# The first gather of the expert stage in two parts, with the first halves of experts 0 and 1 multiplied between them

### What does this kernel compute?

```python
gsel = argmax(softmax(hf @ wg + bg))                  # one of 4 groups
p_top, e_loc = top_k(softmax(le[gsel]), 2)            # two of its 8 experts
def expert_block(xb, e):                              # 32 experts, weights 1024x512, 1024x512, 512x1024
    return (silu(xb @ w1[e]) * (xb @ w3[e])) @ w2[e]
```

### Which lines change?

The product of the first gather is cut in two. TensorE now multiplies all of P[0]'s half, the first of the four blocks of P[1]'s half, then the first halves (c = 0 to 3) of expert 0 and of expert 1, then the other three blocks, then the second halves (c = 4 to 7) of both. `turn(0)`, which stood in the middle of expert 1, comes after all of this, and `gather(1)` after that, as before ahead of expert 2. The list `turns` is written to match: the places of items (0, 0) and (1, 0) are given back before those of (0, 1) and (1, 1). The programs of the other engines are the same, but for the numbers of two places that the planner now gives the other way round.

```diff
-    turns = []
-    for x in range(NE):
+    turns = [(0, 0), (1, 0), (0, 1), (1, 1)]
+    for x in range(2, NE):
         turns += [(x, 0), (x, 1)]
...
+        def first_gather(n, qs):
+            if n == 0:
+                e.wait_ge(oh_set, 3)
+                e.wait_ge(h2n, 4)
+            for q in qs:
+                c = 4 * n + q
+                m = acc(e, P[n][:, 128 * q:128 * q + 128], [(xn[:, i, 128 * c:128 * c + 128], OH[0][:, i, :]) for i in range(4)])
+            if qs[-1] == 3:
+                m.then_inc(ga_mm, 1)
+
+        def first_up(x, h):
+            i = item_of[x, h]
+            w13 = slot_at(i, 0, 4096).rearrange("p (w c n) -> p w c n", w=2, c=4)
+            e.wait_ge(ga_xt, h + 1)
+            e.wait_ge(slot_in[where[i]], landed[i])
+            for c in range(4 * h, 4 * h + 4):
+                xt = XT[0][:, c, 64 * x:64 * x + 64]
+                mm(e, P[2 + x][64:128, :], xt, w13[:, 0, c % 4, :], c == 0, c == 7)
+                m = mm(e, P[2 + x][0:64, :], xt, w13[:, 1, c % 4, :], c == 0, c == 7)
+            m.then_inc((up_half, up_mm)[h], 1)
...
-        gather(0)
-        for x in range(NE):
+        first_gather(0, (0, 1, 2, 3))
+        first_gather(1, (0,))
+        first_up(0, 0)
+        first_up(1, 0)
+        first_gather(1, (1, 2, 3))
+        first_up(0, 1)
+        first_up(1, 1)
+        turn(0)
+        gather(1)
+        for x in range(2, NE):
...
-            if x >= 2:
-                e.wait_ge(up_hg, x - 1)
+            e.wait_ge(up_hg, x - 1)
...
-                if c == 4 and 1 <= x < NE - 1:
+                if c == 4 and x < NE - 1:
                     turn(x - 1)
...
-            if x == 1:
-                gather(1)
```

More of the change, by code:

```diff
@@ L925, in gather @@
             e.wait_ge(oh_set, 3 * p + 3)
-            if p == 0:
-                e.wait_ge(h2n, 4)
             for n in range(2):
-                if p:
-                    e.wait_ge(ga_xt, 2 * p - 1 + n)
+                e.wait_ge(ga_xt, 2 * p - 1 + n)
                 for q in range(4):
@@ L1023, in tensor @@
                 ctx_cols(4 * (x - 25))
-            if x == 1:
-                gather(1)
-            if 2 <= x < NE - 2 and x % 2 == 0:
+            if x < NE - 2 and x % 2 == 0:
                 if x > 2:
```

### What does the profiler show before the change?

The page is one execution under the profiler, slowest core; times in us unless marked ns, Lnnn a source line. Parts: engine busy times, 40 slices in busy tenths (PEclk is TensorE's granted clock), DMA queues, the critical chain, the costliest instruction groups (busy, mean ns, idle before and its releaser), DMA issues.

```text
span 1456.9 us, 15855 instructions
## 1 busy us (share of the span) xinstructions
PE 1406.6 (97%) x6412; PEld 848.0 (58%) x6412; DVE 598.4 (41%) x1083; ACT 422.0 (29%) x729; POOL 59.1 (4%) x113
## 2 busy tenths in 40 slices
PE   6999999799999999999899999999999999999998
PEld 5777775575433333333333544555457888888887
DVE  5325556735343343334333535376144223224324
ACT  4225766622100100101100322366144222223222
POOL 0001110000210010010000001000000000000000
PEclk9999999999999999999999999999999999999999
DMA  9531117537999999999999711100014223223201
GB/s 354 230 143 58 58 70 321 218 116 296 375 425 424 423 423 427 424 424 423 424 426 425 280 58 58 58 1 1 0 64 168 76 98 116 86 87 116 87 1 58
DMA packets 30003, 303.00 MB, mean 208 GB/s; under 512 B 4204, under 2 KB 4204, under 8 KB 8169
## 3 DMA queue, kind: packets, MB, share of 16 engines
q1 hardware_dynamic: 27224, 297.64, 50.5%
q0 software_dynamic: 2272, 3.52, 0.7%
q10 hardware_dynamic: 432, 0.81, 0.2%
HBM read 301.55 MB, written 4.24 MB: 210 GB/s over the span
## 4 chain that ended last, share of the span: by engine, by line
PE 88%; DMA 5%; DVE 4%; ACT 2%; issue 1%; DVEq 0%; SPq 0%; POOL 0%; ACTq 0%
PE ps L58 83%; DMA ring<-in_w 5%; PE ps L1264 2%; PE ps L987 1%; PE ps L943 1%; DVE TMP L2110 1%; DMA X<-in_x 1%; PE ps L674 0%; PE ps L856 0%; PE ps L902 0%; DVE UL L1894 0%; DVE TMP L2113 0%; DVE B L2173 0%; DVE B L1973 0%; PE ps L1279 0%
## 5 line engine op out<-in xcount | busy, mean ns | idle before, releaser
L58 PE MATMUL ps<-ring,B 128*64 128x512 f32 (+2 forms) x688 | 175.1, 589 | 3.8 <-DVE B L2173 2.5
L58 PE MATMUL ps<-XH,WH 128*128 128x512 f32 (+1 forms) x368 | 140.9, 383 | 1.3 <-DVE XL L1894 0.7
L58 PE MATMUL ps<-XL,WH 128*128 128x512 f32 (+1 forms) x368 | 139.8, 380 | 0.0
L58 PE MATMUL ps<-XH,WL 128*128 128x512 f32 (+1 forms) x368 | 139.7, 380 | 0.0
L58 PE MATMUL ps<-B 128*64 128x512 f32 (+5 forms) x408 | 111.3, 561 | 0.2 <-DMA B<-in_w 0.2
L58 PEld LDWEIGHTS ps<-ring,B 128*64 128x64 f32 (+1 forms) x688 | 55.7, 142 | 93.9 <-issue 88.2
L1607 ACT ACTIVATE TMP<-ps 64x512 f32<-64x512 f32 x32 | 19.0, 594 | 305.4 <-PE ps L58 304.6
L2229 DVE TENSOR_TENSOR X<-ps,X 128x512 f32<-128x512 f32 x112 | 72.2, 686 | 63.5 <-PE ps L58 63.5
L58 PE MATMUL ps<-ring,TMP 128*64 128x512 f32 x336 | 75.2, 593 | 4.3 <-DMA ring<-in_w 4.3
L58 PEld LDWEIGHTS ps<-XH,WH 128*128 128x128 f32 x368 | 69.1, 188 | 16.2 <-DVE XL L1894 1.9
L58 PEld LDWEIGHTS ps<-XH,WL 128*128 128x128 f32 x368 | 69.2, 188 | 13.2
(11 more groups left out here) (335 smaller groups left out, 2302.5 us busy)
## 6 DMA issues: line engine op xcount, KB each, us to landing
ring<-in_w SPq DMA_DIRECT2D x57, 2048.0 KB, 26.2
B<-in_w SPq DMA_DIRECT2D x21, 2048.0 KB, 28.1
ring<-in_w_ada SPq DMA_DIRECT2D x12, 2048.0 KB, 9.1
MORE<-in_w SPq DMA_DIRECT2D x11, 2048.0 KB
TO<-in_w SPq DMA_DIRECT2D x7, 2048.0 KB, 17.6
ring<-in_w_gu SPq DMA_DIRECT2D x7, 2048.0 KB, 8.0
ring<-in_w_in SPq DMA_DIRECT2D x6, 2048.0 KB, 12.3
MORE<-in_w_gu SPq DMA_DIRECT2D x4, 2048.0 KB
```

Of the source, the lines that this page charges most:

```text
L58: return e.matmul(o, l, r, start=first, stop=last, skip_group_check=True)
```

### How fast was the old version?

| | |
|---|---|
| time, median of 3 runs | 1459.45 us (1459.26 to 1461.88) |
| profiled execution, its own time | 1458.61 us |
| its span, first to last instruction | 1456.9 us |
| TensorE busy | 1406.6 us, 97% of the span |
| VectorE busy | 598.4 us, 41% |
| ScalarE busy | 422.0 us, 29% |
| mean granted TensorE clock | 0.998 |
| moved by the DMA engines | 303.00 MB, mean 208 GB/s |

### Faster or slower?

About level: a run takes 0.49% more time than it did.

The changed kernel takes 1467.01 us (median of 6 runs, 1463.63 to 1470.05) against 1459.88 us (6 runs, 1459.26 to 1461.88): 7.1 us slower, ratio 1.0049 with a 95% interval of 1.0038 to 1.0060. The profiled execution took 1467.21 us, with a span of 1465.5 and a mean granted clock of 0.996.

The account below looks back on a forecast made before the run. The weight stream was taken as the clock from some 390 to 805 us, hanging on the fifth issue. Late routing 5.0 plus clock fall 1.6 gave +6.6 us, predicted 1466.0, range 1462.8 to 1468.8.

Parts of the forecast that it names:

- What bounds the stage: Expert stage: the weight stream is the clock from some 390 to 805 us, and time hangs on the fifth issue.
- (a): First halves of experts 0 and 1 moved ahead: first two load issues 3.5 us earlier each, worth 0 alone.
- (b): VectorE's second copy of the first gather waits, holding the routing, first Silu, HG and one_hot(1) back 7.04 us.
- (c): TensorE ahead of gather(1): idle 3.5 and 1.55 us, so gather(1) and the fifth issue come 5.0 us later.
- (d): TensorE's clock falls to 0.50 after idling, costing +1.6 us in gather(1), bounds 0 and 3.2.
- The first rival: Late routing, but no fall of the clock or one over before gather(1): +5.0, 1464.4; chance 0.17.
- (e): POOL's table writes and the table's read back move by 7.04 us; price taken as 0.
- (f): Order of giving back: second and third place change roles, last two down weights' places come out crossed; price 0.
- The sum: Fifth issue: 5.0 + 1.6 = +6.6 us, all reaching the end; 1466.0 on the median's scale.

Follow-up runs that it names:

- down products ahead: Changed kernel with VectorE's second copy behind the routing, plus down products of experts 0 and 1 inside the second gather: 1460.89 us against 1459.74, ratio 1.0009.
- gaps filled exactly: Changed kernel plus unread products: four ahead of turn(0), one behind it, one behind gather(1): 1466.05 us against 1459.22, ratio 1.0045.
- delay at expert 12: Kernel before plus 6 unread products (5.3 us) at the start of expert 12: 1460.67 us against 1459.74, ratio 1.0004.
- the two kernels with filled gaps: Changed kernel plus unread products around turn(0), in two sizings, gaps filled short and gaps filled exactly: 1467.57 and 1466.05 us.
- old turns: Changed kernel with the list turns of before, so the second load waits for the end of expert 0: 1467.00 us against 1459.05, ratio 1.0061.
- routing ahead: Changed kernel with VectorE's second copy of the first gather moved behind the instruction that ends the routing: 1459.02 us against 1459.05, ratio 1.0007.
- gaps filled short: Changed kernel plus three unread products ahead of turn(0) and one behind it: 1467.57 us against 1459.74, ratio 1.0046.
- delay ahead of the fifth issue: Kernel before plus 12 unread products (10.57 us) ahead of gather(1): 1471.53 us against 1459.05, ratio 1.0088.

### Why was the prediction right?

**What bounds the stage** was right for this change: with the order of the later places as it is, the fifth issue moves the end. Delays ahead of it reach the end, 5.3 us at expert 12 do not, and 7 us on the second load do not. It is no rule for other orders: with the down products ahead the tenth issue took its place.

**(a) The early first halves.** Forecast 3.5 us earlier each and worth 0; measured 3.5 and, with the routing no longer held back, a ratio of 1.0007. A worth of up to about 1 us is not excluded.

**(b) and (c) The late routing.** Forecast 5.0 us on the start of the second gather, through idle stretches of 3.5 and 1.55; measured 5.15, through 3.48 and 1.47. Moving one copy took the loss away. This is the step that carries the result, and it is shown.

**(d) The clock.** The fall came as forecast, at 0.50, and lengthened the second gather by 1.6 us, the number taken from the earlier trace rows. The Trainium skill ("TensorE: Matmul & The Clock Gate", "HAM oscillation") says that a TensorE that waits too long between groups of products starts the next one at half clock, and the trace agrees here: 9.01 us against 7.41. That it fell was less certain than the earlier trace rows made it look, as the last section shows: the length of an idle stretch alone does not decide.

What I mis-sized is what the fall is worth. With the fall filled away the fifth issue gained 0.5 us and not 1.6, because VectorE's second copy came 1.1 us behind the end of the faster gather. The prediction had no such lateness. The first rival, +5.0 and 1464.4 if the clock does not fall, has it wrong too: the kernel with the gaps filled exactly is that case, with a fifth issue 6.2 us later than before and a median 6.8 us above its own before. So it is partly luck that 5.0 + 1.6 fits: most of what the sum books under the clock would have been lost without a fall as well.

**(e) and (f)**, the table and the crossed places, were priced at nothing. No wait for either is seen in the profile after; neither price was measured by itself.

**The sum.** Forecast +6.6 at the fifth issue, measured +6.7; at the last wait for a weight it was to be the same (811 to 812 for 805.00) and is +5.7, just short of it. The missing microsecond is the odd one of "before" in the table: beside the delay at expert 12 (453.4) the change is +6.7. Forecast 1466.0, measured 1467.0.

**Open.** Why one of VectorE's two copies of the second gather starts late. It is the second in the two kernels with filled gaps, where it begins about 1.5 us behind the end of POOL's last table write (388.21 and 388.11). In the kernel before and in the changed one it is the first, which TensorE does not wait for:

```profile
379.73 0.69 DVE L2173 TENSOR_TENSOR B<-ps,PRM 128x512 f32<-128x512 f32 x1 [4.84 <-remote]
380.85 0.69 DVE L2173 TENSOR_TENSOR B<-ps,PRM 128x512 f32<-128x512 f32 x1 [0.43 <-PE ps L58]
```

These two are of the kernel before: the first copy comes 6.33 us behind the start of the gather (373.40), and 3.88 in the earlier trace rows; the second is on time. In the changed kernel the first is at 388.24, 6.89 behind the start, of which the fall of the clock explains 1.6 at most, and it begins during a table write, so the writes are no proof.

Open too is why the changed kernel's six runs spread over 6.4 us. Those of before beside the experiments, 15 to 21 runs each, spread over 3.8 to 5.2, and the kernel with the old turns, which has the same fall of the clock, over 2.0 in five runs. So the fall is no explanation.

### What carries over to other kernels?

When a product is cut in two so that something may start earlier, look at every engine that copies its parts: an engine that takes both parts in order, with other work behind them, now holds that work back until the later part is there. Where transfers set the pace, ask which one finds the queue empty; making the ones ahead of it earlier only lengthens the idle stretch, and a gain would need the later places to come sooner as well; no run here reached one.

### What did the runs show of the hardware?

A float32 product with 128 stationary columns and 512 moving ones took 0.88 us (8 products in 7.13 us), while two products with 64 stationary columns each into different halves of a bank took 0.88 us together (16 records of four such pairs in 3.52 us). The granted clock after an idle stretch: TensorE's stretch of 1.86 us ahead of the second four transposes of L997 (L1014 or L1015 in the changed kernels) is in all eleven profiles, at the same place of the program. In seven of them a clock of 0.50 follows, in four it stays at 1.00 (routing ahead, gaps filled short, delay at expert 12, down products ahead). Here it is in the kernel with the delay at expert 12, with the stretch behind it:

```profile
728.01 0.66 PE L997 MATMUL ps<-CST,TO 128*128 128x128 f32 x4 [1.86 <-DVE TO L2265]
...
728.00:731.00 3.00, 2.99 (x16) 1.34 (x18) 0.99 (x2) 0.00 (x0) 0.00 (x0) 1.00 1.03 426
```

In the earlier trace rows the same four transposes took 1.03 us and the three microseconds held 10 records at 0.50. A stretch of 1.92 us was followed by a fall as well (gaps filled short), one of 1.85 (the delay ahead of the fifth issue) and those of 1.71 to 1.78 in the stage of the experts were not. So the same idle stretch may or may not cost the clock, and two rows of one profile, as the prediction used them, do not settle it.
